# Recurrent heads of a two-block layer: levels raised into two buffer pairs, level products issued two by two

**Profiler page.** How to read it: one execution, slowest core, us unless ns; L and a number is a source line. 1 busy time by engine, 2 the same in 40 slices (tenths; PEclk the granted TensorE clock), 3 DMA queues, 4 the chain that set the end, 5 groups by cost and what they waited for, 6 DMA issues and landing times. The chain is left out here.

```text
span 1192.3 us, 19706 instructions
## 1 busy us (share of the span) xinstructions
PE 1178.5 (99%) x7070; PEld 960.6 (81%) x7070; DVE 803.6 (67%) x1838; ACT 692.5 (58%) x1344; POOL 459.4 (39%) x300
## 2 busy tenths in 40 slices
PE   9999999999999999999999999999999999999998
PEld 8777777777887777789777777778988889899897
DVE  6867767775776777767589766776771266475575
ACT  6766666775536778744467888753532353443542
POOL 0301111112520000043477688315354577676663
PEclk9999999999999999999999999999999999999999
DMA  5423254441634332343322112324363324233322
GB/s 203 159 71 107 89 175 143 160 159 40 208 99 126 96 103 93 112 139 104 98 71 89 37 54 72 124 87 126 124 194 107 106 71 122 91 103 111 106 72 71
DMA packets 41040, 131.82 MB, mean 111 GB/s; under 512 B 4576, under 2 KB 7264, under 8 KB 40944
## 3 DMA queue, kind: packets, MB, share of 16 engines
q1 hardware_dynamic: 35360, 121.39, 31.8%
q10 hardware_dynamic: 5584, 9.18, 2.4%
HBM read 127.10 MB, written 2.13 MB: 108 GB/s over the span
## 5 line engine op out<-in xcount | busy, mean ns | idle before, releaser
L1067 PE MATMUL G<-hi,wH 128*128 128x512 f32 x1032 | 419.6, 407 | 1.1 <-DVE qkv L3115 0.5
L1069 PE MATMUL G<-hi,wL 128*128 128x512 f32 x1032 | 403.8, 391 | 0.0
L1068 PE MATMUL G<-lo,wH 128*128 128x512 f32 x1032 | 403.5, 391 | 0.0
L631 POOL TENSOR_TENSOR wL<-w,wH 128x1024 fp32r<-128x1024 f32 x89 | 220.4, 2483 | 435.2 <-ACT wH L2276 434.9
L1067 PEld LDWEIGHTS G<-hi,wH 128*128 128x128 f32 x1032 | 194.5, 188 | 56.9 <-issue 18.0
L1069 PEld LDWEIGHTS G<-hi,wL 128*128 128x128 f32 x1032 | 194.1, 188 | 42.3
L1068 PEld LDWEIGHTS G<-lo,wH 128*128 128x128 f32 x1032 | 194.8, 189 | 38.4 <-issue 1.9
L2276 ACT ACTIVATE wH<-w 128x1024 fp32r<-128x1024 f32 x140 | 147.2, 1054 | 105.0 <-DMA w<-weights_dram 56.1
L416 POOL TENSOR_TENSOR kd<-kd,band 128x256 f32<-128x256 f32 x8 | 6.3, 792 | 196.3 <-DMA kd<-c_dram 196.3
L2849 DVE TENSOR_TENSOR wL<-w,wH 128x1024 fp32r<-128x1024 f32 x51 | 62.5, 1226 | 10.9 <-ACT wH L2276 10.1
L1184 DVE CUSTOM_DVE_ANT_0 adaw<-adaw,scr 128x1024 f32<-128x1024 f32 x36 | 62.7, 1742 | 0.0
(11 more groups left out here) (562 smaller groups left out, 2556.8 us busy)
## 6 DMA issues: line engine op xcount, KB each, us to landing
w<-weights_dram SPq DMA_DIRECT2D x150, 512.0 KB, 3.6
adaw<-ada_dram SPq DMA_DIRECT2D x48, 512.0 KB, 4.4
wp<-weights_dram SPq DMA_DIRECT2D x20, 512.0 KB, 4.4
kd<-c_dram ACTq DMA_DIRECT2D x16, 512.0 KB, 4.9
xT<-x_dram SPq DMA_DIRECT2D x4, 512.0 KB, 7.8
out_dram<-xT SPq DMA_DIRECT2D x8, 256.0 KB, 2.2
scr<-ca_dram SPq DMA_DIRECT2D x2, 512.0 KB, 6.2
kd<-cbias SPq DMA_DIRECT2D x8, 128.0 KB, 4.2
```

The costliest lines, as they stand in the source:

```text
L631: g.tensor_tensor(wL[:, u.slot], raw_home(u), wH[:, u.slot].bitcast(f32), ALU.subtract).then_inc(w_lo, 1)
L1067: mm(home[:, :], whi, H[:, k, :], start=(k == first), stop=False)
L1068: mm(home[:, :], whi, L[:, k, :], start=False, stop=False)
L1069: last = mm(home[:, :], wlo, H[:, k, :], start=False, stop=(k == final))
```

**Old kernel.**

- median of three runs: 1193.68 us
- profiled execution, its span: 1194.04 us, 1192.3 us
- TensorE busy, of the span: 1178.5 us (99%)
- VectorE, ScalarE, GpSimd busy: 803.6, 692.5, 459.4 us
- the recurrent heads' products run from: 678.8 to 789.7 us
- window 1, 706 to 734 us: TensorE, VectorE, ScalarE busy: 27.96, 17.56, 25.51 us
- opening of window 3, 761 to 790 us: the same: 27.27, 24.04, 19.79 us
- granted TensorE clock, run, and 761 to 790 us: 0.996, 0.94

**Computes.**

```python
def hgrn2_mixer(q_raw, f_raw, i_in, g_raw, lb, onorm_w):
    # S_t = diag(f_t) S_{t-1} + (1 - f_t) outer i_t ; o_t = S_t^T q_t ; chunkwise
    q = jax.nn.silu(q_raw) * (HG_DK ** -0.5)
    f = lb + (1.0 - lb) * jax.nn.sigmoid(f_raw)
    log_f = jnp.log(jnp.maximum(f, TINY))
    k = (1.0 - lb) * jax.nn.sigmoid(-f_raw)
    def step(S, xs):
        G = jnp.cumsum(gc, axis=-2)
        o_inter = jnp.einsum('bhik,bhkv->bhiv', qc * jnp.exp(G), S)
        diff = G[:, :, :, None, :] - G[:, :, None, :, :]
        decay = jnp.exp(jnp.where(causal[:, :, None], diff, NEG_BIG))
        A = jnp.einsum('bhik,bhijk,bhjk->bhij', qc, decay, kc)
        o_intra = jnp.einsum('bhij,bhjv->bhiv', A, vc)
        ...
        return S_new, o_inter + o_intra
    ...
    o = o * lax.rsqrt(jnp.mean(o * o, axis=-1, keepdims=True) + EPS)
    o = o * onorm_w
    return o * jax.nn.silu(g_raw)
```

**Change tried.** The query and key buffers get a second pair (`kd` rows 4 and 5 beside 0 to 3): levels 4, 5 and 8 live in it, the others in the first. The raise to such a level, or back, reads one pair and writes the other, and the half that is not multiplied is copied by ScalarE (`leave`). On TensorE products 3 and 4, and 5 and 6, follow each other without a fill between them, and the key transposes `turn_ke` come straight behind product 7. ScalarE's copy of the transposed keys, the forget gates, the first rows and the factor are put in another order; on VectorE the two scalings of the convolution move from the end of window 2 into the opening of window 3, and the last window gets a list of its own.

```diff
-        def raised(t):
-            return kd[:, 2 - 2 * (t % 2), :], kd[:, 3 - 2 * (t % 2), :]
+        def raised(t, n):
+            row = 2 - 2 * (t % 2) + (4 if n in (4, 5, 8) else 0)
+            return kd[:, row, :], kd[:, row + 1, :]
+        def left_behind(t, m, n):
+            q = raised(t, n)[0]
+            return bass.AP(q.tensor, q.offset, [list(q.ap[0]), [SEQ + m, 2], [2 * m, SEQ // (2 * m)], [1, m]])
...
             def product(t, p):
                 pe.wait_ge(sem("h_x"), 8 * t + max(p, 1) + since("h_x"))
+                if p in (4, 6):
+                    pe.wait_ge(*mark("h_moved", 3 * t + p // 2 - 1))
...
             def turn_ke(t):
                 pe.wait_ge(sem("h_x"), 8 * t + 8 + since("h_x"))
+                pe.wait_ge(*mark("h_moved", 3 * t + 3))
...
             def opened(t):
-                turn_ke(t - 1)
                 fill(t, 0)
...
             def window(t):                       # TensorE
                 opened(t)
                 fill(t, 3)
+                fill(t, 4, (0, 1))
                 product(t, 3)
+                product(t, 4)
                 if t == 2:
                     conv_sum()
-                fill(t, 4)
-                product(t, 4)
+                fill(t, 4, (2, 3))
                 fill(t, 5)
                 product(t, 5)
+                product(t, 6)
                 if t == 2:
                     conv_sqsum()
                 fill(t, 6)
-                product(t, 6)
                 fill(t, 7, (0, 1))
                 product(t, 7)
+                turn_ke(t)
                 fill(t, 7, (2, 3))
             def last_window():                   # TensorE
                 opened(3)
-                fill(3, 3, (0, 1))
+                fill(3, 3)
                 product(3, 3)
-                fill(3, 3, (2, 3))
                 product(3, 4)
                 output_m(0, (4, 5))
+                output_m(1, (4, 5))
                 product(3, 5)
-                output_m(1, (4, 5))
                 product(3, 6)
...
+            def leave(t, n):                     # ScalarE
+                m = 1 << (n - 1)
+                act.wait_ge(sem("h_x"), 8 * t + n + since("h_x"))
+                if n == 3 and t > 1:
+                    act.wait_ge(sem("h_o"), t - 1 + since("h_o"))
+                s.activation(left_behind(t, m, n + 1), left_behind(t, m, n), ACT.Copy).then_inc(sem("h_moved"), 1)
...
+            def last_window():                   # ScalarE
...
+                conv_gate_1(0)
+                square_h(2)
+                conv_gate_1(1)
+                leave(3, 3)
+                take_hv(3)
+                root_h(2)
+                raw_h(3, 3, zraw, sem("h_silu"), 3 + since("h_silu"))
+                for k in range(2):
+                    silu_scalar_2(act, "cv", k, cv_th[k])
+                leave(3, 5)
...
             def raise_both(t, n):                # VectorE
                 m = 1 << (n - 1)
-                dve.wait_ge(sem("h_products"), 8 * t + (2 if n == 1 else n + 1) + since("h_products"))
+                if n in (1, 2, 4, 6):
+                    dve.wait_ge(sem("h_products"), 8 * t + (2 if n == 1 else n + 1) + since("h_products"))
+                if n in (4, 6):
+                    dve.wait_ge(*mark("h_moved", 3 * t + n // 2 - 1))
...
-                v.tensor_tensor(moved_on(t, m), moved_on(t, m), by, ALU.mult).then_inc(sem("h_x"), 1)
+                v.tensor_tensor(moved_on(t, m, n + 1), moved_on(t, m, n), by, ALU.mult).then_inc(sem("h_x"), 1)
...
+            def opened(t):                       # VectorE
                 clamped(t)
                 powers(t)
...
                 raise_q(t)
...
+                if t == 3:
+                    conv_scaled(0)
                 raise_both(t, 1)
                 joined(t, 0)
                 joined(t, 1)
+                if t == 3:
+                    conv_scaled(1)
+                raise_both(t, 2)
+                raise_both(t, 3)
+                joined(t, 2)
...
-                if t == 2:                       # the end of VectorE's window
-                    for k in range(2):
-                        conv_scaled(k)
```

**Predicted.** The prediction took TensorE to bound the stretch of the four recurrent heads. Its terms, -2.8 (pairing and transposes), -3.4 (last-window stall) and +2.5 (new waits), summed to -3.7 us: 1190.0 us, between 1186.0 and 1195.0.

**Outcome.** New time over old: 1.0047, so close to no change.

The changed kernel takes 1197.92 us (median of six runs, 1196.44 to 1198.8) against 1193.28 us before (six runs too, the three above among them): ratio 1.0047, 95% interval 1.0031 to 1.0063. It is slower by about 4.6 us, above the range of the prediction.

A forecast was written before the change was run, and what follows sets the result against it.

The forecast's parts named there:

- Pairing the products and moving the key transposes: TensorE, four windows: pairing removes two interruptions of wide matmuls per window, 2.3 us; key transposes behind product 7, 0.5 us.
- The stall at the opening of the last window: TensorE idles 1.08 + 0.64 us there and the lower clock costs another 1.7 us; 3.4 us, most of which should go.
- the scalings of the convolution: Two VectorE operations ending window 2, 1.82 us each, said to make VectorE late; moved behind the raised queries.
- the term for new waits: Twelve added ScalarE copies, about 0.6 us each; products 4 and 6 may wait 1 to 2 us in the last window; 2.5 us overall.
- strongest way to the other side: Copies queued on full ScalarE hold each pair's second product some 1.2 us, eight times; clock falls; ends near 1200 us.

**Why the prediction was wrong.**

The prediction forecast a gain of 3.7 us to 1190.0 us, inside 1186 to 1195 us; the change cost about 4.6 us, to 1197.92 us (ratio 1.0047, 1.0031 to 1.0063).

**The main cause of the loss is VectorE's order at the end of the last window.** There TensorE waited 3.22 us for the last head's states, and the clock behind the wait was 0.75 for 6 us; the stage from the last state update to the sum of squares grew from 4.47 to 8.90 us, +4.43 us, about the size of the whole loss. With VectorE doing the last head's states ahead of a modulation block (a product and sum over a loaded tile that only a later part of the layer needs), and its normalisation, gating and low part ahead of two blocks that wait for their loads, and nothing else altered, the kernel took 1193.07 us, ratio 1.0005 (0.9992 to 1.0017), and that stage 4.65 us: the loss was gone. Putting the states first alone was not enough (1196.89 us): the wait moved on to the low part, 2.9 us, because the third block waits for a load that is issued only when the first is done.

VectorE was late there mainly because of what the change put ahead. Head 2's normalisation, gating and low part now come behind the last joins, so the low part waits 0.82 us for ScalarE, and the first step of the last head's gate (`silu_z`, L1081 before and L1088 after), the block and the states come behind all of it. Timelines before, and then after:

```profile
792.72 2.22 DVE L1081 SCALAR_TENSOR_TENSOR scr<-zraw,scr 128x512 f32<-128x512 f32 x1
796.10 0.29 DVE L3210 COPY scr<-T 128x128 f32<-128x128 f32 x1
...
792.00 2.39 POOL L631 TENSOR_TENSOR wL<-w,wH 128x1024 fp32r<-128x1024 f32 x1 [0.37 <-ACT wH L2276]
...
795.23 0.83 PE L1922 MATMUL T<-qkv,scr 128*128 128x128 f32 x6
```
```profile
793.76 0.69 DVE L3274 TENSOR_TENSOR lo<-O,hi 128x512 fp32r<-128x512 f32 x1 [0.82 <-ACT hi L2623]
794.37 0.68 DVE L1088 SCALAR_TENSOR_TENSOR scr<-zraw,scr 128x512 f32<-128x512 f32 x1
...
798.27 0.28 DVE L3254 COPY scr<-T 128x128 f32<-128x128 f32 x1
```

Before, VectorE began that step 2.51 us ahead of the last state update (795.23 us), and after, 1.32 us behind it (793.05 us): 3.83 us. The states' first copy came 0.87 us behind the update before and 5.22 us behind it after, 4.35 us later, so only 0.52 us are left for what lies between. The first modulation block took 3.37 us there, where it took 1.22 us before, since GpSimd's weight subtraction had begun beside it; but before the change such a subtraction met the gate's step just ahead of the block, 2.22 us for 0.68 us. So the hold was not new, and is a small part of the change's loss, though it could be had back: with that subtraction moved later the block took 1.22 us and the wait at the outputs fell to 1.07 us (the kernel stayed at 1197.9 us in its one run, since TensorE then waited 3.0 us for the low part).

**The two gains were there, and sized well.** Pairing the products and moving the key transposes was put at 2.8 us; the stages from a head's third level product to its state update became shorter by 3.55 us over four windows. The stall at the opening of the last window was put at 3.4 us and gave back 3.58 us. Its reason was only half right: the prediction took the scalings of the convolution as 1.82 us each, which is a mean. One took 0.75 us and the other 2.90 us, beside a subtraction of GpSimd, and in their new place, where GpSimd was idle, they took 0.74 us. The 2.15 us of that one meeting are more than the 1.73 us that TensorE waited there. No run moved the scalings alone, so their share of the gain is not shown; and that the new place lies clear of a subtraction is luck as far as the prediction goes, which did not know of the meeting.

**The step that failed is the term for new waits, "I allow 2.5 us over all windows".** It measured 10.9 us: 3.49 at the first state update, 1.92 and 1.09 in the next two openings, 4.43 at the last (the lower clock behind them counted in). The prediction looked for them at the second product of each pair, also in its strongest way to the other side, and those products never waited for a copy. It did not follow what a faster window meets at its end: the key copy, the states, the raised queries and the last low part, where VectorE and ScalarE had been barely in time. VectorE's 24.04 us of work in 29 us of the last window stood in the table and was not used.

**The first window's loss hid the gains, and is explained in part.** The wait of 3.49 us is for the key copy on ScalarE: counted from head 0's first product, TensorE came to the update 1.18 us earlier than before, and the copy 2.31 us later. With the copy put ahead of the convolution terms that wait vanished, but the outputs behind it waited 3.06 us instead of 0.90 us (1199.94 us). With the first terms put ahead of the second copy and the next head's forget gate it halved, but the last level product waited 1.3 us in its place (1197.25 us). With the three copies of that window moved to VectorE, beside the other order of VectorE's end told above, it vanished, and the kernel took 1191.52 us against 1193.07 us with that order alone. That points to the copies, 0.62 us each plus their waits for the raises, as what delays ScalarE and the terms behind them; but 1.55 us lies near the noise, and the raised queries remained 1.24 us late. In that run the next head's forget gate still stood ahead of the first terms on ScalarE, 1.82 us, and GpSimd's addition of these terms began 8.91 us behind head 0's first product, 7.09 us before: 1.82 us. That fits the rest, but no run moved the gate with the copies gone from ScalarE, so it is not shown. The 1.09 us of the second opening are mostly two waits, 0.52 us for the states and 0.45 us for the raised queries; why these came late stays open.

**What to carry to other kernels.**

Where one engine is busy all the time, a shorter stage is worth only as much as the next thing it waits for is early: follow each gain to the next stage's first operands and ask which engine makes them, and what stands ahead of them in its order. Work that nobody needs yet, above all work that itself waits for a load, belongs behind the chain that ends the stage. And look at each instruction behind a mean: here two scalings of 1.82 us were one of 0.75 and one of 2.90 us, and the difference was another engine's work beside the second. When one wait is taken away, look for the next on the same chain before expecting the time: here two had to go together before the time moved.

**What the runs showed of the hardware.**

A VectorE operation on two SBUF tensors that meets a GpSimd subtraction gets no wait in the trace, only a longer duration. The modulation block began at 794.97 us beside a subtraction from 794.89 to 797.27 us and ended 1.07 us behind it: 3.37 us, and 1.22 us where no subtraction ran. The gating product took 2.56 us instead of 0.68 us in the same way, and in the kernel before a scaling took 2.90 us instead of 0.75 us. The other way round, a subtraction that began 0.04 us behind a low part on VectorE (790.54 and 790.50 us of the changed kernel) took 2.89 us, 2.38 us at 794.89 us. Raises that read one operand from PSUM stayed at 0.68 us on average over the windows. The Trainium skill, page "SBUF — State Buffer", section "Who interferes with whom", says that a VectorE instruction with two SBUF inputs contends with a GpSimd instruction that reads SBUF, and that the order of issue decides which of the two blocks; these rows agree. On the modulation block the hold cost 2.15 us, and the wait at the last outputs was as much shorter without it (3.22 and 1.07 us).

The same wait did not always cost the same clock. Behind the 3.5 us wait at the first state update the granted clock between 676 and 710 us was 1.00 in the profile of the changed kernel (first line), and 0.90 in that of the kernel with VectorE's end of the last window put in the other order (second line; the clock is the third number from the end):

```profile
676.00:710.00 34.00, 28.13 (x260) 22.30 (x259) 23.77 (x48) 25.95 (x45) 25.50 (x19) 1.00 0.11 34
676.00:710.00 34.00, 30.25 (x266) 24.25 (x268) 23.25 (x46) 28.02 (x48) 25.31 (x19) 0.90 0.08 21
```

In the second the later waits of that opening (0.90 and 1.24 us) were absent: TensorE ran at the lower level for part of the time instead of waiting (granted clock 0.55 between 700 and 705 us, nearly 1.2 GHz), and head 1's first product started no earlier (29.57 us behind head 0's, and 29.2 us in the changed kernel).
